# Expert tables side by side: one gather of 8 KB rows per slot, in one ring of twelve buffers

## The chip, the cores and the metric

The kernel runs on one Trainium2 chip with all 8 cores. Each core works alone on 128 of the 1024 tokens; nothing is exchanged between cores, but all of them read from the chip's memory at once. A core has TensorE (PE, matrix products; its weight loads are listed as PEld), VectorE (DVE), ScalarE (ACT), GpSimd (POOL), SyncE (SP, which here only issues transfers) and 16 DMA engines that move data between memory (HBM) and the on-chip buffer. The metric is the device time in microseconds (us) of the slowest core; the figure given is the median of three runs.

## The reference

The block is a token mixer (a gated recurrence and a sliding-window attention) followed by a retrieval layer of experts that are single neurons. Only the second is touched. For each token it does this:

```
q = (ht @ wq).reshape(T, PEER_HEADS, PEER_DKEY)            # 8 heads
s1, s2 = scores of the two halves of q against 128 subkeys each
v1, i1 = lax.top_k(s1, 16);  v2, i2 = lax.top_k(s2, 16)
cand = (v1[..., :, None] + v2[..., None, :]).reshape(T, PEER_HEADS, 256)
sc, ci = lax.top_k(cand, 16)
idx = e1 * 128 + e2                                        # a row of 16384
gates = softmax(sc)
act = gelu(einsum('td,thkd->thk', xb, u[ib]))
y   = einsum('thk,thkd->td', act * gates, v[ib])
```

So each token fetches 8 x 16 = 128 rows of `u` and the same 128 rows of `v`, each of 1024 float32 values (4 KB). The result is `x + y`, normalised. For 128 tokens of a core that is 128 x 128 x 2 x 4 KB = 134.2 MB out of two tables of 64 MB.

## The kernel before

The function `mixer` computes the first part and ends near 190 us; `experts` does the rest. In both, each engine has its own hand-written program, and the engines meet at semaphores. The tokens of a core are the 128 partitions.

A **slot** is one of the 128 expert choices of all tokens together: head `h = slot // 16`, place `k = slot % 16`. One indirect DMA issued by POOL (a gather, line 989) fetches for a slot the row of `u` (or `v`) that each of the 128 tokens has chosen: 128 rows of 4 KB, 0.5 MB. The chosen row numbers are in the tile `rows`.

What happens to a slot:

- POOL gathers its `u` row into one of six buffers `u[slot % 6]`. It may do so once the dot product of slot - 6 is done (semaphore `dot`).
- DVE multiplies it with the normalised token and sums (line 1140, result in `dots`). This is called a dot below.
- After four dots (a set, `SET = 4`), ACT applies Gelu (line 1205), multiplies with the four gates (line 1210, `wts`) and builds for each slot a diagonal matrix of the weights (line 1217, `diag`).
- POOL gathers the `v` row into one of six buffers `vr[slot % 6]`, once the product of slot - 6 has been read by PE (semaphore `vd`).
- PE multiplies the diagonal matrix with the `v` row and adds it up in PSUM (line 1276: two halves of 512 columns, four entries of the trace per slot). The last two slots, 126 and 127 (`ON_PE = 126`), are added by DVE instead (line 1149).

POOL goes through sets of four: four gathers of `u` of set n, then four gathers of `v` of set n - 1. The transfers run in the order of issue on one queue.

Between the dots of head h, DVE also chooses the experts of head h + 1: `choose(h + 1, n)` for n = 0 to 15, two steps after each dot with k = 0 to 6 and one after k = 7 and k = 8. Step 14 writes `rows` of the next head, for which POOL waits before that head's first gather. Step 15 (line 1117 on) waits for an exponential of ACT (semaphore `gx`), which stands in ACT's program behind the diagonal matrices of the head's first set and behind a score product of PE (line 1245), which in turn stands behind PE's products of that set. For the first head, `choose_first` does all steps ahead of the first dot, and frees the first eight slots early.

The end is: the last products, `add_to_x` (line 1014) for both halves, the sum of squares on ACT, a normalisation factor, and two halves of output through SP.

The buffers of the rings are places that the mixer no longer needs: `wb`, `uring` and `vring`.

## Time and profile before

| | before |
|---|---|
| median of 3 runs (lowest to highest) | 657.37 us (653.95 to 658.12) |
| span of the profiled execution, slowest core (core 7) | 655.9 us |
| spans of the eight cores | 646.6 to 655.9 us |
| PE busy | 477.3 us (73%) |
| DVE busy | 384.1 us (59%) |
| POOL busy | 337.7 us (51%) |
| ACT busy | 194.1 us (30%) |
| read from memory per core | 171.13 MB |

The profile is that of one execution on its slowest core. The share of busy time is an average over the whole span; the mixer and the expert part have different limits, so each must be read by itself. The share of the DMA engines is the mean over the core's 16. "Idle before" an instruction is put down to whatever released it last; "issue" means that nothing in the trace explains the wait.

### The profile page before, as it was taken

The page shows a single profiled execution, that of the slowest core. Times are in us where ns is not written, and L with a number is a line of the kernel's source. Part 1 is how long each engine was busy: PE and PEld are TensorE (multiplying, and loading weights), DVE is VectorE, ACT ScalarE, POOL GpSimd, SP SyncE. Part 2 cuts the span into 40 slices and gives each one's busy share as a digit, 9 for nine tenths or more (in the row PEclk, how much of TensorE's full clock was granted, in tenths as well). Part 3 has the DMA queues.
Part 4 walks back from the last instruction along what each step waited for, and adds up shares of the span by engine and source line. Part 5 has one row for each costly group of instructions (what it writes and reads, how often), then busy time and mean ns, then how long its engine had stood idle before and what let it go on. Part 6 is the DMA issues. An engine that isn't in the chain of part 4 may idle for free.

```text
span 655.9 us, 5332 instructions; the slowest of 8 cores (646.6 to 655.9 us)
## 1 busy us (share of the span) xinstructions
PE 477.3 (73%) x1624; PEld 277.4 (42%) x1624; DVE 384.1 (59%) x813; ACT 194.1 (30%) x473; POOL 337.7 (51%) x278
## 2 busy tenths in 40 slices
PE   0899999799998067586686686867756676785655
PEld 0678778587747023243243242324323322331222
DVE  4987689988827844555464474455555446444333
ACT  3646754234311224015014104201501413211221
POOL 2333734510001767655756875855674577668631
PEclk9999999699999578787898878978878797789888
DMA  8695432006992999999999999999999899999982
GB/s 278 201 325 172 143 120 90 32 1 236 273 326 68 299 321 316 314 334 271 307 330 327 311 321 329 301 317 323 293 315 320 247 301 324 330 324 331 336 287 99
DMA packets 44555, 172.01 MB, mean 262 GB/s; under 512 B 5360, under 2 KB 6768, under 8 KB 42864
## 3 DMA queue, kind: packets, MB, share of 16 engines
q0 software_dynamic: 36864, 134.23, 63.9%
q1 hardware_dynamic: 7664, 37.44, 17.4%
q8 instruction: 13, 0.21, 0.1%
q14 instruction: 14, 0.11, 0.0%
HBM read 171.13 MB, written 0.52 MB: 262 GB/s over the span
## 4 chain that ended last, share of the span: by engine, by line
PE 19%; DMA 19%; POOL 13%; issue 8%; another core or an unknown queue 5%; ACT 4%; DVE 2%; DVEq 0%; POOLq 0%; ACTq 0%
PE ps L1276 15%; DMA uring<-peer_v,e_rows 9%; DMA vring<-peer_v,e_rows 8%; POOL wb L989 6%; POOL vring L989 4%; POOL uring L989 3%; PE ps L1237 2%; DMA wb<-peer_u,e_rows 2%; ACT L1187 1%; PE ps L1252 1%; ACT e_wts L1210 1%; ACT e_diag L1217 1%; ACT e_ss L1182 1%; PE ps L1245 0%
## 5 line engine op out<-in xcount | busy, mean ns | idle before, releaser
L1276 PE MATMUL ps<-uring,e_diag 128*128 128x512 f32 x336 | 183.4, 700 | 82.7 <-DMA uring<-peer_v,e_rows 33.2
L1140 DVE SCALAR_TENSOR_TENSOR e_junk<-wb,e_h 128x1024 f32<-128x1024 f32 x86 | 104.9, 1227 | 100.2 <-DMA wb<-peer_u,e_rows 88.9
L989 POOL DMA_INDIRECT wb<-peer_u,e_rows x86 | 98.5, 1145 | 106.2 <-DVE e_rows L1066 65.6
L1276 PEld LDWEIGHTS ps<-uring,e_diag 128*128 128x128 f32 x336 | 74.1, 228 | 185.1 <-issue 145.2
L1276 PE MATMUL ps<-vring,e_diag 128*128 128x512 f32 x168 | 94.4, 714 | 59.5 <-DMA vring<-peer_v,e_rows 39.9
L989 POOL DMA_INDIRECT uring<-peer_v,e_rows x84 | 87.9, 1046 | 54.9 <-PE ps L1276 32.7
L1276 PEld LDWEIGHTS ps<-vring,e_diag 128*128 128x128 f32 x168 | 37.9, 232 | 111.5 <-issue 97.2
L1140 DVE SCALAR_TENSOR_TENSOR e_junk<-vring,e_h 128x1024 f32<-128x1024 f32 x42 | 51.5, 1230 | 51.2 <-DMA vring<-peer_u,e_rows 31.7
L989 POOL DMA_INDIRECT vring<-peer_v,e_rows x44 | 48.3, 1097 | 36.6 <-PE ps L1276 23.9
L989 POOL DMA_INDIRECT vring<-peer_u,e_rows x42 | 47.0, 1118 | 18.1 <-issue 11.4
L728 PE MATMUL ps<-m_wa_hi,m_xhi 128*128 128x512 f32 x112 | 45.7, 408 | 0.3 <-DVE m_ez L333 0.3
L728 PE MATMUL ps<-m_wa_hi,m_xlo 128*128 128x512 f32 x112 | 44.5, 398 | 0.0
L728 PE MATMUL ps<-wa_lo,m_xhi 128*128 128x512 f32 x112 | 44.5, 397 | 0.0
L1176 ACT COPY e_qT<-ps 128x256 f32<-128x256 f32 x8 | 3.0, 370 | 139.9 <-PE ps L1237 110.1
L1205 ACT ACTIVATE e_acts<-e_dots 128x4 f32<-128x4 f32 x32 | 6.6, 206 | 119.7 <-DVE e_junk L1140 105.0
L1217 ACT ACTIVATE e_diag<-ident,e_wts 128x128 f32<-128x128 f32 x126 | 40.5, 390 | 2.3 <-PE ps L1276 1.2
L272 POOL TENSOR_TENSOR m_xraw<-m_xraw,m_g1c 128x1024 f32<-128x1024 f32 x7 | 17.3, 2471 | 41.4 <-DMA m_xraw<-xT 41.4
L277 POOL TENSOR_TENSOR m_xlo<-m_xraw,m_xhi 128x1024 fp32r<-128x1024 f32 x7 | 19.9, 2838 | 26.8 <-ACT m_xhi L559 26.8
L284 POOL TENSOR_TENSOR wb_lo<-wb,m_wb_hi 128x2048 fp32r<-128x2048 f32 x4 | 18.8, 4727 | 20.7 <-ACT m_wb_hi L553 20.7
L1210 ACT ACTIVATE e_wts<-e_gates,e_acts 128x1 f32<-128x1 f32 x128 | 27.2, 283 | 1.0
L1117 DVE TENSOR_REDUCE e_zsum<-e_gates 128x1 f32<-128x16 f32 x8 | 1.4, 169 | 39.3 <-ACT e_gates L1187 39.3
L728 PEld LDWEIGHTS ps<-m_wa_hi,m_xhi 128*128 128x128 f32 x112 | 21.5, 192 | 5.6 <-issue 0.9
(234 smaller groups left out, 680.3 us busy)
## 6 DMA issues: line engine op xcount, KB each, us to landing
wout<-w_out SPq DMA_DIRECT2D x1, 4096.0 KB, 14.5
wa<-w_query SPq DMA_DIRECT2D x2, 2048.0 KB, 12.5
m_xraw<-xT SPq DMA_DIRECT2D x7, 512.0 KB, 8.1
m_xst<-x SPq DMA_DIRECT2D x7, 512.0 KB, 4.0
wa<-w_z SPq DMA_DIRECT2D x2, 1024.0 KB, 10.0
wa<-w_i SPq DMA_DIRECT2D x2, 1024.0 KB, 16.1
wb<-w_swq SPq DMA_DIRECT2D x1, 2048.0 KB, 9.7
wb<-w_q SPq DMA_DIRECT2D x1, 2048.0 KB, 14.7
```

Of the source, the lines that this page charges most:

```text
L272: nc.gpsimd.tensor_tensor(xraw[:], xraw[:], g1c[:].unsqueeze(2).broadcast_to([P, DC, P]), ALU.mult).then_inc(S["xs"], 1)
L277: nc.gpsimd.tensor_tensor(xlo[:, j % 2], xraw[:], xhi[:, j % 2].bitcast(F32), ALU.subtract).then_inc(S["xlo"], 1)
L284: nc.gpsimd.tensor_tensor(stream_lo[1][:, cs], stream[1][:, cs], wb_hi[:, cs].bitcast(F32), ALU.subtract).then_inc(S[part + "_lo"], 1)
L728: done = mm(out, xv[:, c, :], wv[:, c, :], start=(c == 0 and m == 0), stop=(c == DC - 1 and m == 2))
L989: pool.indirect_dma_start(ring[s % RING], None, table, bass.IndirectOffsetOnAxis(ap=at, axis=0)).then_inc(landed[s % RING], 16)
L1140: v.scalar_tensor_tensor(junk[:, slot % 2], u[slot % RING], 1.0, h2[:], ALU.mult, ALU.mult, accum_out=dots[:, slot:slot + 1]).then_inc(S[" ...
L1182: f(ss[:, h], bank(B_S + h % 2)[:, 0:2 * P].rearrange("p (n t) -> p n t", n=2), ACT.Copy, scale=stat[:, 3, 0:1]).then_inc(S["ss_sb"], 1)
L1205: s.step(f(acts[:, at], dots[:, at], ACT.Gelu))
L1210: done = s.mark(f(wts[:, slot:slot + 1], gates[:, h, k:k + 1], ACT.Copy, scale=acts[:, slot:slot + 1]))
L1217: f(diag[:, slot % DIAGS], ident[:], ACT.Copy, scale=wts[:, slot:slot + 1]).then_inc(S["diag"], 1)
L1237: done = mm(bank(B_Q + h % 2)[:, n * P:(n + 1) * P], w[:, c, at:at + P], hT[:, c, :], start=(c == 0), stop=(c == DC - 1))
L1276: done = mm(bank(B_Y + half), diag[:, slot % DIAGS], vr[slot % RING][:, HALVES[half]], start=(slot == 0), stop=(slot == ON_PE - 1))
```

## The change

On the host, the two tables are laid side by side as one table `peer_uv` of 16384 rows of 8 KB. One gather per slot fetches both rows (128 rows of 8 KB, 1 MB) into one buffer of a ring of twelve; `u` and `vr` become the first and second half of each buffer. There are 128 gathers in place of 256. A buffer is free again when PE has read its `v` half (semaphore `vd`), 12 slots back; the wait for `dot` is gone from POOL, and PE and the last two additions of DVE have no wait of their own for `v`. The ring takes in `wout`, and two places in `wb` which hold the first query weights until the second head's queries are done, hence the wait at `LATE` (slot 10). DVE chooses the next head's experts with three steps after each dot of k = 0 to 4 and the last after k = 5.

```diff
-        RING, DIAGS, SET = 6, 8, 4
+        RING, DIAGS, SET = 12, 8, 4
...
-        u, vr = rings[:RING], rings[RING:2 * RING]
+        u, vr = [r[:, 0:D] for r in rings], [r[:, D:2 * D] for r in rings]
...
-            def gather(s, table, ring, landed, used):
+            def gather(s):
 
                 if s >= RING:
-                    pool.wait_ge(used, s - RING + 1)
+                    pool.wait_ge(S["vd"], s - RING + 1)
+                elif s == LATE:
+                    pool.wait_ge(S["q_ps"], 2)
                 at = rows[:, s // TOPK, s % TOPK:s % TOPK + 1]
-                pool.indirect_dma_start(ring[s % RING], None, table, bass.IndirectOffsetOnAxis(ap=at, axis=0)).then_inc(landed[s % RING], 16)
-
-
-            for n in range(NHK // SET + 1):
-                if n < NHK // SET:
-
-                    if n == 0:
-                        pool.wait_ge(S["rows"], 1)
-                    elif n == TOPK // SET // 2:
-                        pool.wait_ge(S["rows"], 2)
-                    elif n % (TOPK // SET) == 0:
-                        pool.wait_ge(S["rows"], n // (TOPK // SET) + 2)
-                    for s in range(n * SET, (n + 1) * SET):
-                        gather(s, a["peer_u"], u, u_in, S["dot"])
-                if n > 0:
-                    for s in range((n - 1) * SET, n * SET):
-                        gather(s, a["peer_v"], vr, v_in, S["vd"])
+                pool.indirect_dma_start(rings[s % RING], None, a["peer_uv"],
+                                        bass.IndirectOffsetOnAxis(ap=at, axis=0)).then_inc(uv_in[s % RING], 16)
+
+            for s in range(NHK):
+                if s == 0:
+                    pool.wait_ge(S["rows"], 1)
+                elif s == TOPK // 2:
+                    pool.wait_ge(S["rows"], 2)
+                elif s % TOPK == 0:
+                    pool.wait_ge(S["rows"], s // TOPK + 2)
+                gather(s)
...
-                dve.wait_ge(u_in[slot % RING], 16 * (slot // RING) + 16)
+                dve.wait_ge(uv_in[slot % RING], 16 * (slot // RING) + 16)
...
-                if h + 1 < PH and k <= 8:
-                    for n in {7: (14,), 8: (15,)}.get(k, (2 * k, 2 * k + 1)):
+                if h + 1 < PH and k <= 5:
+                    for n in range(3 * k, min(3 * k + 3, 16)):
                         choose(h + 1, n)
...
-                dve.wait_ge(v_in[slot % RING], 16 * (slot // RING) + 16)
...
-                    pe.wait_ge(v_in[slot % RING], 16 * (slot // RING) + 16)
...
-    for n in ("peer_u", "peer_v"):
-        shared[n] = arr(n)[0]
+    shared["peer_uv"] = np.concatenate([arr("peer_u")[0], arr("peer_v")[0]], 1)
```

Two places show how the order moves. The first is POOL's program at the start of the expert part; `wb`, `vring`, `uring` and `wout` are buffers of the rings, `e_rows` the chosen rows, `e_dot` and `e_vd` the semaphores of finished dots and of buffers read by PE. Before:

```order
L989 DMA wb<-peer_u,e_rows 128x1024 [waits e_rows]
L989 DMA wb<-peer_u,e_rows 128x1024 x3
L989 DMA vring<-peer_u,e_rows 128x1024 x2
L989 DMA wb<-peer_u,e_rows 128x1024 [waits e_dot] x2
L989 DMA vring<-peer_v,e_rows 128x1024 x2
L989 DMA uring<-peer_v,e_rows 128x1024 x2
L989 DMA wb<-peer_u,e_rows 128x1024 [waits e_dot,e_rows]
L989 DMA wb<-peer_u,e_rows 128x1024 [waits e_dot]
L989 DMA vring<-peer_u,e_rows 128x1024 [waits e_dot] x2
L989 DMA uring<-peer_v,e_rows 128x1024 x2
L989 DMA vring<-peer_v,e_rows 128x1024 [waits e_vd] x2
```

And now:

```order
L990 DMA wb<-peer_uv,e_rows 128x2048 [waits e_rows]
L990 DMA wb<-peer_uv,e_rows 128x2048
L990 DMA vring<-peer_uv,e_rows 128x2048 x2
L990 DMA uring<-peer_uv,e_rows 128x2048 x2
L990 DMA wout<-peer_uv,e_rows 128x2048 x2
L990 DMA wout<-peer_uv,e_rows 128x2048 [waits e_rows]
L990 DMA wout<-peer_uv,e_rows 128x2048
L990 DMA wb<-peer_uv,e_rows 128x2048 [waits e_q_ps]
L990 DMA wb<-peer_uv,e_rows 128x2048
L990 DMA wb<-peer_uv,e_rows 128x2048 [waits e_vd] x2
L990 DMA vring<-peer_uv,e_rows 128x2048 [waits e_vd] x2
L990 DMA uring<-peer_uv,e_rows 128x2048 [waits e_vd,e_rows]
```

Before, the seventh gather of 0.5 MB waits for a dot, and from then on waits for `dot` and `vd` alternate on one engine; now twelve gathers of 1 MB have no wait for a buffer, and all later ones wait for `vd` alone.

The second place is DVE's program in the first head, from the last steps of choosing on; the 128x1024 instruction is the dot. Before:

```order
L1140 SCALAR_TENSOR_TENSOR e_junk,e_dots<-vring,e_h 128x1024 [waits e_dot,e_u_in5,e_dve_steps]
L1055 CAST e_c12f<-e_c 128x32
L1057 TENSOR_TENSOR e_onehot<-e_c12f,e_iota 128x512 [waits e_dve_steps]
L1140 SCALAR_TENSOR_TENSOR e_junk,e_dots<-wb,e_h 128x1024 [waits e_dot,e_u_in0,e_dve_steps]
L1060 TENSOR_TENSOR e_onehot<-e_onehot,e_i12f 128x512
L1063 TENSOR_REDUCE e_e<-e_onehot 128x32 [waits e_dve_steps]
L1140 SCALAR_TENSOR_TENSOR e_junk,e_dots<-wb,e_h 128x1024 [waits e_dot,e_u_in1,e_dve_steps]
L1065 SCALAR_TENSOR_TENSOR e_rowf<-e_e 128x16
L1066 CAST e_rows<-e_rowf 128x16 [waits e_dve_steps]
L1140 SCALAR_TENSOR_TENSOR e_junk,e_dots<-wb,e_h 128x1024 [waits e_dot,e_u_in2]
L1117 TENSOR_REDUCE e_zsum<-e_gates 128x1 [waits e_gx]
```

And now:

```order
L1135 SCALAR_TENSOR_TENSOR e_junk,e_dots<-uring,e_h 128x1024 [waits e_dot,e_uv_in4,e_dve_steps]
L1055 TENSOR_TENSOR e_onehot<-e_onehot,e_i12f 128x512
L1058 TENSOR_REDUCE e_e<-e_onehot 128x32 [waits e_dve_steps]
L1060 SCALAR_TENSOR_TENSOR e_rowf<-e_e 128x16 [waits e_dve_steps]
L1061 CAST e_rows<-e_rowf 128x16 [waits e_dve_steps]
L1135 SCALAR_TENSOR_TENSOR e_junk,e_dots<-uring,e_h 128x1024 [waits e_dot,e_uv_in5]
L1112 TENSOR_REDUCE e_zsum<-e_gates 128x1 [waits e_gx]
```

`rows` of the next head is written after the dot of slot 4 instead of slot 7, and the wait for `gx` stands behind the dot of slot 5 instead of slot 8.

## Rows read from the trace of the kernel before

**Rows 1.** Page, part 2: busy share of the DMA engines in 40 slices, tenths.
```profile
DMA  8695432006992999999999999999999899999982
```
**Rows 2.** Page, part 3: queue, packets, MB, share of 16 engines over the span.
```profile
q0 software_dynamic: 36864, 134.23, 63.9%
q1 hardware_dynamic: 7664, 37.44, 17.4%
```
**Rows 3.** Windows of core 7: length, busy of PE, PEld, DVE, ACT, POOL, clock, DMA, GB/s.
```profile
180.00:195.00 15.00, 13.93 (x47) 6.61 (x46) 4.53 (x13) 2.87 (x13) 0.00 (x0) 1.00 0.98 313
225.00:625.00 400.00, 277.71 (x656) 127.50 (x657) 201.62 (x486) 95.96 (x310) 264.96 (x242) 0.84 0.98 314
635.00:640.00 5.00, 4.68 (x6) 2.13 (x7) 0.00 (x0) 2.19 (x5) 0.66 (x1) 0.50 0.47 186
640.00:645.00 5.00, 5.00 (x12) 2.12 (x12) 1.10 (x1) 0.00 (x0) 1.21 (x2) 0.95 0.55 166
```
**Rows 4.** Windows of cores 3 and 5, same columns.
```profile
core 3: us, PE busy (x) PEld busy (x) DVE busy (x) ACT busy (x) POOL busy (x), PEclk, DMA share, GB/s
180.00:195.00 15.00, 13.21 (x56) 7.32 (x55) 6.81 (x17) 2.95 (x14) 0.00 (x0) 1.00 0.98 331
225.00:625.00 400.00, 276.81 (x657) 126.28 (x658) 206.15 (x498) 96.03 (x311) 270.42 (x244) 0.85 0.99 319
...
core 5: us, PE busy (x) PEld busy (x) DVE busy (x) ACT busy (x) POOL busy (x), PEclk, DMA share, GB/s
...
180.00:195.00 15.00, 13.93 (x45) 6.62 (x44) 4.02 (x12) 2.86 (x13) 0.00 (x0) 1.00 0.97 302
225.00:625.00 400.00, 281.54 (x656) 129.13 (x657) 200.45 (x482) 94.42 (x304) 265.64 (x241) 0.84 0.98 315
```
**Rows 5.** DMA view of core 7, 180 to 190 us: packets and their sizes.
```profile
DMA packets 229, 3.23 MB, mean 323 GB/s; under 512 B 32, under 2 KB 32, under 8 KB 32
```
**Rows 6.** Timeline of core 7, first gather: start us, us, engine, what, idle before.
```profile
210.98 1.11 POOL L989 DMA_INDIRECT wb<-peer_u,e_rows  x1 [65.65 <-DVE e_rows L1066]
```
**Rows 7.** Page, part 5: the dots in `wb` buffers.
```profile
L1140 DVE SCALAR_TENSOR_TENSOR e_junk<-wb,e_h 128x1024 f32<-128x1024 f32 x86 | 104.9, 1227 | 100.2 <-DMA wb<-peer_u,e_rows 88.9
```
**Rows 8.** Waits of core 7, 215 to 646 us: total, times, longest us.
```profile
DVE e_zsum L1117 <- ACT e_gates L1187: 39.3, 7, 9.5
POOL uring L989 <- PE ps L1276: 32.7, 19, 7.6
```
**Rows 9.** Timeline, two sets on PE with different idle times before them.
```profile
609.03 5.74 PE L1276 MATMUL ps<-uring,e_diag 128*128 128x512 f32 x8 [6.87 <-DMA uring<-peer_v,e_rows]
...
621.51 7.11 PE L1276 MATMUL ps<-uring,e_diag 128*128 128x512 f32 x16 [3.31 <-DMA uring<-peer_v,e_rows]
```
**Rows 10.** Timeline of core 7, the end.
```profile
628.89 0.93 POOL L989 DMA_INDIRECT uring<-peer_v,e_rows  x1 [0.71 <-PE ps L1276]
...
634.13 0.21 ACT L1205 ACTIVATE e_acts<-e_dots 128x4 f32<-128x4 f32 x1 [10.35 <-DVE e_junk L1140]
634.37 0.85 ACT L1210 ACTIVATE e_wts<-e_gates,e_acts 128x1 f32<-128x1 f32 x4
...
635.32 6.25 PE L1276 MATMUL ps<-vring,e_diag 128*128 128x512 f32 x8 [6.70 <-DMA vring<-peer_v,e_rows]
635.34 0.69 ACT L1217 ACTIVATE e_diag<-ident,e_wts 128x128 f32<-128x128 f32 x2
...
639.34 0.94 POOL L989 DMA_INDIRECT vring<-peer_v,e_rows  x1 [9.52 <-PE ps L1276]
...
641.40 7.03 PE L1276 MATMUL ps<-uring,e_diag 128*128 128x512 f32 x16
...
646.77 1.28 DVE L1149 SCALAR_TENSOR_TENSOR xown<-vring,e_wts,xown 128x1024 f32<-128x1024 f32 x1 [1.59 <-DMA vring<-peer_v,e_rows]
...
648.09 1.28 DVE L1014 TENSOR_TENSOR xown<-xown,ps 128x512 f32<-128x512 f32 x2
```

More of the change, by code:

```diff
@@ L915, in _, with experts @@
             window_half_out(7, D // HW * (DC - HG))
-def experts(nc, a, ident, xown, mixT, quarters, rings, wout, ps, hand):
+def experts(nc, a, ident, xown, mixT, quarters, rings, LATE, wout, ps, hand):
     with ExitStack() as ctx:
@@ L960, in experts @@
         HALVES = [slice(half * HW, (half + 1) * HW) for half in range(2)]
-        u_in = [sem(f"u_in{n}") for n in range(RING)]
-        v_in = [sem(f"v_in{n}") for n in range(RING)]
+        uv_in = [sem(f"uv_in{n}") for n in range(RING)]
         names = "out_ps x1 ss ms rs h2 xT_ps hT q_ps qT s_ps ss_sb sx gx rows gates dot diag wts vd y fin".split()
@@ L1310, in build @@
         quarters = [wb[:, streamed:].rearrange("p (c n) -> p c n", c=DC), wa[:, 0], wa[:, 1], wq3[:]]
-        rings = [wb[:, n * D:(n + 1) * D] for n in range(streamed // D)] + [more[:, n, :] for more in (vring, uring) for n in range(4)]
+        pairs = [wb[:, n * 2 * D:(n + 1) * 2 * D] for n in range(streamed // (2 * D))]
+        for held, width in ((vring, 4), (uring, 4), (wout, DC)):
+            pairs += [held[:, n:n + 2, :].rearrange("p n d -> p (n d)") for n in range(0, width, 2)]
+        late = len(pairs)
+        pairs += [wb[:, streamed + n * 2 * D:streamed + (n + 1) * 2 * D] for n in range(streamed // (2 * D))]
         mixer(nc, a, ident, xown, mixT, wa, wa_lo, wb, wb_lo, quarters, wout, ps, hand)
-        experts(nc, a, ident, xown, mixT, quarters, rings, wout, ps, hand)
+        experts(nc, a, ident, xown, mixT, quarters, pairs, late, wout, ps, hand)
 def lay_out(inputs):
```

## The prediction

> **What bounds the kernel now.** I read the strip of the DMA engines first. From the slice in which the experts begin almost every digit is 9 [rows 1], although DVE and POOL are busy for about half of the time and PE for 70% (201.62, 264.96 and 277.71 of 400 us, [rows 3]). The queue that POOL feeds moves 134.23 MB and keeps the 16 engines busy for 63.9% of the span [rows 2]: 0.639 x 655.9 = 419.1 us. The first gather is issued at 210.98 [rows 6] and the last lands just before the addition at 646.77 that waits for it [rows 10]: 435.7 us. So the expert part is the time of the transfers, 419.1 us, plus 16.6 us in which they don't run, plus 9.3 us from the last landing to the end at 655.9.
>
> Where are the 16.6 us? Some 2 us are the first issue (1.11 us, rows 6) and its way to the engines (an estimate: as much again). Between 225 and 625 us the share is 0.98 [rows 3], so some 8 us are lost in small pieces. The rest lies at the end: 0.47 and 0.55 in the two windows from 635 to 645 us [rows 3]. Rows 10 show why: `v` has six buffers, so the gathers of slots 126 and 127 wait for PE to read slots 120 and 121, and POOL stands idle for 9.52 us up to 639.34.
>
> **What the change does, step by step.**
>
> *Bytes and packets.* The bytes stay. 134.23 MB in 36864 packets [rows 2] are 32768 rows of 4 KB and 256 x 16 small ones; afterwards it is 16384 rows of 8 KB and half as many small ones, if a row stays one packet. What does a larger packet cost? No row shows one of 8 KB in a gather. The nearest are the query weights before the experts: 3.23 MB in 229 packets of which 197 are of 8 KB or more, 16 KB in the mean [rows 5]. In the window 180 to 195 us, with all cores loading, core 7 moves 313 GB/s at a share of 0.98, so 319 at a full share; core 3 331 / 0.98 = 338; core 5 302 / 0.97 = 311. The 4 KB gathers of the same cores give 314 / 0.98 = 320, 319 / 0.99 = 322 and 315 / 0.98 = 321 [rows 3, 4]. So packets four times as large move 5% faster on one core, 3% slower on another and the same on the third, in the mean 323 against 321. I take the price of a byte as unchanged: 0 us, between -21 us (419 x 5%) and +13 us (419 x 3%).
>
> The Trainium skill's page "HBM Reference" (Specifications) gives a core about 358 GB/s while both cores of a pair stream; 134.23 MB at that rate would be 375 us instead of 419, an estimate from that page. The trace shows 311 to 338 with packets of either size, so the page's figure isn't reached by the large ones either.
>
> *POOL.* 128 gathers fewer. The queue is full while POOL is busy for two thirds, so this gives nothing by itself. The cover is the queue; without it, it would be 128 x 1.2 us.
>
> *Idle time of the DMA engines.* Now a buffer is held from issue until PE has read it. A slot takes 419.1 / 128 = 3.27 us. Take a set whose last row lands at time 0. The dot ends at 1.3 [rows 7], Gelu and weights take 1.1 us, the first diagonal 0.35 [rows 10], PE reads the first slot in 4 x 0.44 = 1.8 us at the full clock (641.40: 16 entries in 7.03 us) or 3.1 at the low one (635.32: 8 in 6.25). So the buffer is free at 5 to 7 us, and with issue and way the next transfer is ready at 7 to 9. At time 0 the eight slots behind it are already issued, 26 us of transfers. That leaves 17 us. Once per head, the wait for `gx` comes between: today it stops DVE seven times for 39.3 us, 9.5 at most [rows 8]. It moves from the ninth dot to the sixth, nearer to what releases it (a whole set through ACT and PE), so 6 to 9 us each time. And three choosing steps per slot: DVE is busy 201.62 us in 400, of which 400 / 3.27 = 122 dots of 1.3 us make 159; the other 43 us over 7.6 heads are 5.6 us per head, 16 steps of 0.35 us, with gaps between dependent ones perhaps 0.6. A dot and three steps fit in 3.27 us. So in the worst set 17 - 9 = 8 us remain, and behind `gx` are two dots to catch up (2.5 us). POOL's wait for PE (32.7 us for `uring` alone, rows 8) will then be long and harmless, since the queue stays full. I expect a share of 0.99 to 1.0 throughout. What can't go is the spread between the 16 engines: a row set is there when the slowest engine is done. I have no row for it; the bounds are 0 and the 8 us that are lost today between 225 and 625, and I take the middle, 4 us. So idle time falls from 16.6 to 2 + 4 = 6: **-10.6 us** (bounds -14.6 and -6.6).
>
> *The end.* Today the last `u` row comes long before the last `v` row, so dots, Gelu and weights are done at 635.2, and after the last landing (646.7) there is one addition of 1.28 us, which PE's last product (641.40 + 7.03 = 648.4) outlasts by little; then 7.8 us from 648.09 to the end. Now `u` and `v` of slot 127 land together, and behind them stand: dot 1.3, Gelu and weights 1.2, two diagonals 0.7, and PE's products of slots 124 and 125, 8 entries. These take 3.5 us at the full clock; the DVE additions of 126 and 127 (2.6 us) run beside them. Whether the clock is high depends on PE's pause before. A set that began after a pause of 3.31 us ran at 0.44 us per entry, one after 6.87 us took 5.74 us for 8 [rows 9]. The set of slots 120 to 123 starts some 9.6 us before the last landing and takes 7.1 to 9.4, so the pause is 3.4 to 5.7 us: I take the middle of 3.5 and 5.7, 4.6. Sum: 1.3 + 1.2 + 0.7 + 4.6 + 7.8 = 15.6 us, against 9.3 today: **+6.3 us** (5.2 to 7.4).
>
> *The start.* Slots 0 to 9 are issued without any wait, 10 and 11 after queries that are done by then; the first dot comes later by half a gather, 1.6 us, behind a full queue: 0.
>
> **Sum**: 655.9 - 10.6 + 6.3 = 651.6 us for core 7. Others have less idle time to lose. Core 3 (its span is 652.4) has a share of 0.99 between 225 and 625 us [rows 4], 4 us less idle there than core 7, so I give it a gain of 6.6 us where core 7 has 10.6: 652.4 - 6.6 + 6.3 = 652.1. Over eight cores the slowest ends at about 652.5, half a microsecond being left for chance. The median of the runs shown lies 1.5 us above the profiled span: **654 us**, 0.5% less than 657.4.
>
> **Rivals.**
>
> *Large rows move faster* (0.2). For it: core 3's 338 GB/s [rows 4], 5% above its gathers. Against it: core 5 and 7. At half to all of that gain, 10 to 21 us: 654 - 14 = 640 us. The Trainium skill's page "DMA: Bandwidth & Descriptors" (Rules for kernel authors) asks for at least 1 MiB per DMA, and each gather grows from 0.5 to 1 MiB; it counts some 2 us of fixed cost per DMA. By that the change should give much. The trace shows gathers issued back to back at a share of 0.98, where a fixed cost is hidden.
>
> *The single ring starves the queue* (0.14), which ends slower. Place: the set behind the wait for `gx`, once in each of seven heads. POOL stands in one line for `vd`; if DVE's stop and the spread of the engines together exceed the 17 us above, the fast engines run dry. For it: today's longest stop of 9.5 us [rows 8], and that each buffer is now held some 7 us beyond its landing. Against it: 8 us of slack remain. It decides from 1.5 us of idle per head (654 + 10.5 = 664.5, over 1% slower); at 3 us per head it is 654 + 21 = 675 us.
>
> *The idle time isn't the ring's* (0.13). If the 8 us in the middle are engine spread and gaps between packets, they stay, and only the end's pause goes: 654 + 4 = 658, no change.
>
> **How the numbers follow.** The forecast's own case has 0.53, 647 to 660 (idle -4 to +4, clock of the end, +-3 for the price of a byte). 1% is about what a measurement of this kernel can tell from no change: the borders are 650.8 and 663.9. Faster: 0.19 from the large rows and 0.16 of the forecast's case. Same: 0.36 of the forecast's case, 0.1 of the idle time that stays, 0.01 of the large rows. Slower: 0.14 from starving, 0.01 and 0.03 from the others' ends. The range leaves out the better half of the large rows and most of the starving: 641 to 664.
>
> **What would show it.** Queue of POOL: half the packets and a busy time near 419 us (near 400: large rows are cheaper). DMA share between 225 and 625 of 0.99 or more, and no dip ahead of the last landing. The first dot near 217, waits of POOL for PE in all sets, the wait at the `gx` step 6 to 9 us each. From the last landing to the end 15 to 17 us. The prediction is wrong if the queue's busy time changes by over 2%, or if the DMA strip shows a dip per head.

## The result and the profile after

| | before | after |
|---|---|---|
| median (lowest to highest) | 657.5 us (653.95 to 658.12), 4 runs | 634.16 us (633.07 to 646.84), 4 runs |
| ratio to before, 95% interval | | 0.9635 (0.9588 to 0.9682) |
| span of the slowest core | 655.9 us (core 7) | 631.3 us (core 0) |
| span of core 7 | 655.9 us | 627.7 us |

The kernel became 3.6% faster. Any of these kernels has some executions a few per cent slower, with the cores of one die at a lower clock (646.84 above is one), and the ratios and their intervals leave these out, so they can differ from the quotient of two medians. The forecast was 654.0 us in a range of 641 to 664: the time lies 7 us below the range. "Faster" had a chance of 0.35, and the rival "large rows move faster" (640 us) one of 0.2.

Page of after: the span, busy time of the engines (part 1), the DMA rows of part 2 and the two queues of part 3 (they answer to [rows 1, 2]):

```profile
span 631.3 us, 5075 instructions; the slowest of 8 cores (625.4 to 631.3 us)
...
PE 472.4 (75%) x1624; PEld 277.9 (44%) x1624; DVE 383.1 (61%) x813; ACT 194.0 (31%) x473; POOL 196.4 (31%) x150
...
DMA  8896435000997399999999999999999999999980
GB/s 216 279 272 211 136 99 166 1 33 10 319 323 250 116 317 344 341 344 346 318 341 342 341 345 339 327 337 341 338 346 337 328 340 340 341 343 336 338 321 33
...
q0 software_dynamic: 18432, 134.23, 62.3%
q1 hardware_dynamic: 7664, 37.44, 18.9%
```

The strip has only nines from the first gather to the last, without a dip per head. POOL's queue is busy for 0.623 x 631.3 = 393.3 us for the same 134.23 MB; on the eight cores it is 392 to 394 us, where before it was 415 to 420. That is 23 to 27 us or some 6% less, three times the 2% from which the prediction called itself wrong.

Core 7 can be compared with itself. Its queue in the DMA view, and the first gather, first dot, last dot and last products in its timeline (first number the start, second the length):

```profile
q0 software_dynamic: 18432, 134.23, 62.6%
```

```profile
210.43 1.11 POOL L990 DMA_INDIRECT wb<-peer_uv,e_rows  x1 [63.26 <-DVE e_rows L1061]
...
216.06 1.23 DVE L1135 SCALAR_TENSOR_TENSOR e_junk<-wb,e_h 128x1024 f32<-128x1024 f32 x1 [0.91 <-DMA wb<-peer_uv,e_rows]
...
612.43 1.23 DVE L1135 SCALAR_TENSOR_TENSOR e_junk<-wout,e_h 128x1024 f32<-128x1024 f32 x1 [1.26 <-DMA wout<-peer_uv,e_rows]
614.86 2.60 DVE L1143 SCALAR_TENSOR_TENSOR xown<-wout,e_wts,xown 128x1024 f32<-128x1024 f32 x2 [1.20 <-ACTq L1207]
615.36 5.28 PE L1269 MATMUL ps<-uring,e_diag 128*128 128x512 f32 x8 [5.37 <-ACT e_diag L1211]
619.88 1.48 DVE L1009 TENSOR_TENSOR xown<-xown,ps 128x512 f32<-128x512 f32 x2 [2.42 <-PE ps L1269]
```

The queue is busy for 0.626 x 627.7 = 392.9 us. From the first issue at 210.43 to the last landing just before 612.43 it is 402.0 us, so 9.1 us are idle; from there to the end at 627.7 it is 15.3 us. (612.43 is when the dot that waits for the row begins; from 610 to 612.4 the engines have a share of 0.05.)

| core 7 | before | after | difference | forecast |
|---|---|---|---|---|
| first issue at | 211.0 | 210.4 | -0.5 | 0 |
| queue busy | 419.1 | 392.9 | **-26.2** | 0 (-21 to +13) |
| issue to landing, queue not busy | 16.6 | 9.1 | -7.5 | -10.6 (-14.6 to -6.6) |
| last landing to the end | 9.3 | 15.3 | +6.0 | +6.3 (5.2 to 7.4) |
| span | 655.9 | 627.7 | -28.2 | -4.3 |

One term carries the miss: the price of a byte. The experiments ask where it comes from, and after that whether the ring, the steps of choosing and the end do what was said of them.

Two windows of core 0 after: the weight loads ahead of the experts, and the middle of the expert part (columns as in [rows 3]); then, from its waits between 215 and 640 us, the `gx` step and POOL's wait for a buffer, which answer to [rows 8]:

```profile
180.00:195.00 15.00, 13.83 (x51) 7.22 (x52) 5.14 (x16) 2.81 (x13) 0.00 (x0) 1.00 1.00 328
225.00:600.00 375.00, 270.71 (x656) 125.80 (x657) 205.43 (x496) 93.68 (x302) 132.75 (x119) 0.84 0.99 339
```

```profile
POOL wb L990 <- PE ps L1269: 78.5, 31, 10.5
POOL uring L990 <- PE ps L1269: 68.0, 16, 10.5
POOL wout L990 <- PE ps L1269: 67.6, 33, 10.5
...
DVE e_zsum L1112 <- ACT e_gates L1181: 46.7, 7, 9.6
```

The middle runs at 339 / 0.99 = 342 GB/s at a full share; on the eight cores it is 338 or 339 at 0.99. Before, it was 320 to 322 on the cores shown [rows 3, 4], and 319 to 324 on all eight. The weight loads move 328 at 1.00 here, slower than the gathers that follow them, and at a full share 311 to 341 from core to core, before (311 to 338) as after. They were my measure of "large packets", and they were a wrong one.

### The profile page after: what moved, and what is told of

Same layout as the page of the kernel before. It is cut to its first block, busy times and chain, and to the rows that moved or that the text cites. A ratio compares the mean times of both kernels' runs of the same rounds, so it can differ in the third digit from the quotient of the medians.

```text
span 631.3 us, 5075 instructions; the slowest of 8 cores (625.4 to 631.3 us)
## 1 busy us (share of the span) xinstructions
PE 472.4 (75%) x1624; PEld 277.9 (44%) x1624; DVE 383.1 (61%) x813; ACT 194.0 (31%) x473; POOL 196.4 (31%) x150
## 3 DMA queue, kind: packets, MB, share of 16 engines
q0 software_dynamic: 18432, 134.23, 62.3%
## 4 chain that ended last, share of the span: by engine, by line
DMA 33%; PE 25%; ACT 4%; issue 4%; DVE 2%; POOL 1%; DVEq 0%; POOLq 0%; ACTq 0%
PE ps L1269 20%; DMA wout<-peer_uv,e_rows 19%; DMA vring<-peer_uv,e_rows 10%; DMA wb<-peer_uv,e_rows 4%; PE ps L1231 3%; ACT e_wts L1204 2%; PE ps L1246 1%; ACT e_diag L1211 1%; DVE e_junk L1135 1%; ACT e_acts L1199 1%; POOL wout L990 0%; POOL wb L990 0%; ACT e_junk L1161 0%; DVE xown L1009 0%; ACT L1181 0%
## 5 line engine op out<-in xcount | busy, mean ns | idle before, releaser
L1269 PE MATMUL ps<-wb,e_diag 128*128 128x512 f32 x168 | 89.6, 686 | 54.4 <-ACT e_diag L1211 54.4
L1269 PE MATMUL ps<-wout,e_diag 128*128 128x512 f32 x160 | 86.3, 692 | 29.3 <-ACT e_diag L1211 29.3
L990 POOL DMA_INDIRECT wb<-peer_uv,e_rows x42 | 48.3, 1149 | 149.4 <-PE ps L1269 78.5
L1269 PE MATMUL ps<-uring,e_diag 128*128 128x512 f32 x88 | 56.7, 803 | 39.3 <-ACT e_diag L1211 39.3
L1269 PEld LDWEIGHTS ps<-wb,e_diag 128*128 128x128 f32 x168 | 36.3, 221 | 103.4 <-ACT e_diag L1211 59.8
L1135 DVE SCALAR_TENSOR_TENSOR e_junk<-wb,e_h 128x1024 f32<-128x1024 f32 x42 | 51.1, 1226 | 45.8 <-DMA wb<-peer_uv,e_rows 45.5
L1135 DVE SCALAR_TENSOR_TENSOR e_junk<-wout,e_h 128x1024 f32<-128x1024 f32 x42 | 51.0, 1224 | 42.5 <-DMA wout<-peer_uv,e_rows 42.0
L990 POOL DMA_INDIRECT wout<-peer_uv,e_rows x42 | 43.9, 1045 | 70.4 <-PE ps L1269 67.6
L1269 PEld LDWEIGHTS ps<-uring,e_diag 128*128 128x128 f32 x88 | 22.0, 261 | 70.9 <-ACT e_diag L1211 44.2
L990 POOL DMA_INDIRECT uring<-peer_uv,e_rows x22 | 26.2, 1193 | 72.0 <-PE ps L1269 68.0
L1269 PE MATMUL ps<-vring,e_diag 128*128 128x512 f32 x88 | 39.6, 592 | 0.0
L1112 DVE TENSOR_REDUCE e_zsum<-e_gates 128x1 f32<-128x16 f32 x8 | 1.4, 169 | 46.7 <-ACT e_gates L1181 46.7
```

The costliest lines, as they stand in the source:

```text
L990: pool.indirect_dma_start(rings[s % RING], None, a["peer_uv"], bass.IndirectOffsetOnAxis(ap=at, axis=0)).then_inc(uv_in[s % RING], 16)
L1112: s.step(v.reduce_sum(zsum[:, 0:1], gates[:, h, :], AX_X))
L1135: v.scalar_tensor_tensor(junk[:, slot % 2], u[slot % RING], 1.0, h2[:], ALU.mult, ALU.mult, accum_out=dots[:, slot:slot + 1]).then_inc(S[" ...
L1269: done = mm(bank(B_Y + half), diag[:, slot % DIAGS], vr[slot % RING][:, HALVES[half]], start=(slot == 0), stop=(slot == ON_PE - 1))
```

## The experiments

"Before" is the kernel before on the same chip. Rates are GB/s divided by the DMA share in the window from 225 to 600 us; 134.23 MB at 320, 332 and 341 GB/s are 419, 404 and 394 us. All edits are to the changed kernel.

### Is it the larger row? Two gathers of 4 KB again

**two_tables**: the ring of twelve and the whole schedule stay, but each slot is fetched by two gathers from two tables.

```diff
-                pool.indirect_dma_start(rings[s % RING], None, a["peer_uv"], ...
+                for part, table in enumerate((a["peer_u"], a["peer_v"])):
+                    pool.indirect_dma_start(rings[s % RING][:, part * D:(part + 1) * D], None, table, ...
```

> The changed kernel with one part undone: u and v stay two tables, and each slot is fetched by two gathers of 4 KB rows into the same pair of buffers of the same ring of twelve, with the same choosing schedule and the same end. Theory A (the larger row makes the byte cheaper): the queue's busy time goes back from 393 to about 419 us, the 4 KB packets take what they took before, and the time is 634 + 26 = about 660 us. Theory B (the deeper ring and the simpler order keep the queue running, packet size is worth little): 634 to 640 us, queue busy near 400. If both share it, 645 to 650 us.

Measured: 685.76 us, ratio 1.0251 (1.0137 to 1.0365) to before (664.74). Window of core 1, then of core 5, the slowest:

```profile
225.00:600.00 375.00, 263.23 (x622) 121.72 (x623) 197.37 (x483) 89.09 (x284) 260.66 (x233) 0.81 0.98 320
...
225.00:600.00 375.00, 237.57 (x589) 114.31 (x590) 186.77 (x480) 84.67 (x266) 229.06 (x216) 0.77 0.92 300
```

And core 0's queue, whose span is 665.2 us:

```profile
q0 software_dynamic: 36864, 134.23, 63.4%
```

At a full share the two windows give 326 or 327 GB/s, and the eight cores 318 to 332, with the middle at 322: near before and not near 342. Core 0's queue is busy for 0.634 x 665.2 = 422 us, as long as before. The large row, then, and not the ring, brings the speed. The time is 25 us above what theory A said, because there is idle time too that neither theory had: core 5 has a share of 0.92. POOL is busy 260.66 us with 233 gathers on core 1, 1.12 us each, so two take at least 2.2 of a slot's 3.3 us, and POOL would catch up slowly after a wait for PE. hw_tables below bears on this.

**two_halves**: also two gathers, but both from the joint table (viewed as 32768 rows of 4 KB, index doubled), so that the second fetches the neighbour of what the first fetched.

> As two_tables, but u and v of an expert lie side by side in memory as in the change; the two halves of an 8 KB row are fetched by two gathers of 4 KB, one right after the other. Tells the neighbourhood in memory from the size of the packet. If neighbourhood is what pays: like the changed kernel, 634 to 642 us, queue busy 393 to 400. If the packet size (or the number of gathers) is what pays: like two_tables, about 660 us, queue busy about 419.

Measured: 662.04 to 681.68 us in four runs, too scattered for a ratio. Window of core 0:

```profile
225.00:600.00 375.00, 265.81 (x638) 122.71 (x639) 198.31 (x478) 91.33 (x293) 274.29 (x239) 0.83 0.99 324
```

327 GB/s, and 321 to 333 on the eight cores with the middle at 326, against 322 in two_tables; core 0's queue is busy for 0.636 x 648.2 = 412 us. Lying side by side is worth a few us as long as the pieces are fetched apart, not the 26 of the change.

**rows16k**: rows of 16 KB, 64 gathers of 2 MB, a ring of six buffers of the same total size.

> The changed kernel with rows of 16 KB: the same bytes in 64 gathers of 2 MB, each for two slots at once, a ring of six. The row numbers are computed as 63 e1 + e2 so that they fit the 8192 wide rows, so the experts are not the reference's. Theory A in its strong form (each doubling of the row makes the byte cheaper by 6%): queue busy 393 x 0.94 = about 370 us, 612 us. In its weak form (a fixed part per packet that 8 KB has already halved: 26 us from 4 to 8 KB, 13 from 8 to 16): queue busy 380 us, 622 us. If 8 KB is all there is to gain, as the 16 KB packets of the query weights suggest: 634 to 638 us.

Measured: 640.41 us, ratio 0.9555 (0.9451 to 0.966). Window of core 5, the slowest:

```profile
225.00:600.00 375.00, 270.40 (x649) 125.20 (x650) 201.09 (x497) 93.56 (x302) 64.05 (x58) 0.83 0.99 334
```

334 / 0.99 = 337 there, 339 to 343 on the others: no more than with 8 KB. The gain ends at 8 KB.

**same**: the changed kernel once more, beside seq8k, ring8 and tail.

> The changed kernel once more, as the level on this chip for the three others. 0.96 to 0.97 of the kernel before, queue busy 393 us, 8 KB packets at 383 ns.

Measured: 639.5 us, ratio 0.967 (0.954 to 0.98) to before (672.45): the result stands on another chip.

### Packet, number of transfers, or order in memory?

Four things change together from before to after: the size of a piece, the number of transfers, who fetches what next to what, and POOL's load. These kernels keep the engines' work and replace the choice of rows: token p of slot s gets row 128 s + p.

**seq8k**: gathers of 8 KB as in the changed kernel, rows in order.

> The changed kernel, but token p of slot s fetches row 128 s + p of the joined table, in place of the chosen experts (the choosing runs all the same, and its result is thrown away): each gather reads 1 MB that lies in one piece, like the loads of the query weights from which I had taken the price of large packets. If the piece's order in memory made those loads slow (all engines near each other in memory), the 8 KB packets now take about 390 to 410 ns and the queue is busy 400 to 420 us: 641 to 661 us. If the order doesn't matter: 383 ns, 393 us, like the changed kernel. If neighbourhood helps: less than 375 ns.

Measured: 637.89 us, ratio 0.9661 (0.9525 to 0.9797); same in the same comparison 0.967. Window of core 5:

```profile
225.00:600.00 375.00, 267.92 (x648) 124.37 (x648) 206.34 (x507) 93.60 (x300) 136.83 (x125) 0.84 1.00 341
```

340 or 341 GB/s on all cores, as in the changed kernel. For rows of 8 KB order doesn't matter.

**hw8k**: the same rows by plain loads from SyncE, POOL idle.

```diff
-                pool.indirect_dma_start(rings[s % RING], None, a["peer_uv"], ...
+                sp.dma_start(rings[s % RING], a["peer_uv"][s * P:(s + 1) * P, :]).then_inc(uv_in[s % RING], 16)
```

> As seq8k (token p of slot s takes row 128 s + p; the chosen experts are not used), but the transfers are issued by SP as plain loads in place of POOL's gathers, with the same waits and the same ring. Plain loads are what I took the price of a large packet from (319 to 323 GB/s at a full share). If a plain load is slower by itself: packets above 395 ns, queue busy 405 us or more. If they are as fast as the gathers (383 ns, 393 us), then those loads were slowed by what ran beside them, and they were no measure for the gathers.

Measured: 636.53 us, ratio 0.96 (0.9515 to 0.9685). Window of core 5:

```profile
225.00:600.00 375.00, 272.44 (x659) 126.22 (x660) 204.01 (x497) 93.79 (x302) 0.00 (x0) 0.85 1.00 339
```

339 to 342 GB/s on the eight cores. Plain loads of 8 KB pieces are as fast as the gathers, so my rate for large packets in the window 180 to 195 us fell short because of that stretch and not because of plain loads. In hw8k itself the eight cores move 299 to 327 GB/s at a full share in those 15 us and 339 to 342 later. What slows and scatters them there stays open.

**hw4k** and **hw2k**: the same 128 plain loads of 1 MB, but the piece that lies together in memory is 4 or 2 KB.

```diff
-    sp.dma_start(rings[s % RING], a["peer_uv"][s * P:(s + 1) * P, :])
+    sp.dma_start(rings[s % RING].rearrange("p (t d) -> p t d", t=2), a["peer_uv"][:, s * P:(s + 1) * P, :].rearrange("t p d -> p t d"))
```

> As hw8k (rows in order, plain loads issued by SP, 128 transfers of 1 MB, the same ring and waits), but the table is laid out so that each transfer reads two pieces of 4 KB per token from two places: the packets are of 4 KB, the number and size of the transfers is that of the change. If the packet's size is the cause: 4 KB packets at 200 to 204 ns, the transfers busy 19 to 26 us more than in hw8k (393), 650 to 662 us. If 256 transfers in place of 128 are the cause: 191 ns per packet, as hw8k, 636 us.

> The same with four pieces of 2 KB per token. If each packet carries a fixed part beside the price of its bytes (from 8 to 4 KB: 2 x 202.5 - 383 = 22 ns for one packet more, 9 ns of it seen in undisturbed packets), two more packets per 8 KB cost 44 ns: 8 KB take 449 ns, the transfers are busy 460 us, 705 us. If only pieces below 8 KB as such are slow (4 and 2 KB alike): 405 ns, 415 us, 658 us.

Measured: hw4k 641.8 us, ratio 0.9698 (0.9622 to 0.9773); hw2k 674.55 us, ratio 1.0186 (1.0072 to 1.0301). Windows of core 5 of hw4k and of core 6 of hw2k:

```profile
225.00:600.00 375.00, 266.04 (x648) 122.91 (x648) 200.79 (x485) 92.30 (x298) 0.00 (x0) 0.84 1.00 332
```

```profile
225.00:600.00 375.00, 260.54 (x608) 120.46 (x609) 190.90 (x472) 86.66 (x275) 0.00 (x0) 0.80 0.99 308
```

So pieces of 8, 4 and 2 KB give about 340, 332 and 313 GB/s, some 395, 404 and 429 us of queue time. The step from 8 to 4 KB is worth some 10 us, not the 24 that lie between the gathers. With 2 KB it is 34 us more than with 8, between the two expectations of hw2k (67 and 22), of which neither was right. Half the effect was still without a cause, and two more kernels were made for it.

**seq4k**: two_tables with the rows in order. **hw_tables**: hw4k as 256 plain loads of 0.5 MB from the two tables.

> The run two_tables once more, with the same 256 gathers of 4 KB rows from two tables, but token p of slot s reads row 128 s + p, so the rows lie in order; the output is not the reference's. Open is why 4 KB rows fetched by gathers keep a queue busy for 415 to 419 us, while plain loads with pieces of the same size (hw4k) took 403 to 406. Rival A, order: scattered 4 KB rows cost more than rows in order; then the queue is busy for about 405 us and a packet takes 196 to 197 ns. Rival B, gathers: what costs is the gathers themselves or their number; then it stays at 415 to 419 us and 201 to 203 ns. The time is 683 us, give or take 10, by B, up to 12 us less by A; the queue's busy time decides.

> The run hw4k once more, as plain loads by SyncE, but from two tables with a transfer of its own for each half of a buffer: 256 transfers of 0.5 MB with rows of 4 KB in order; the output is not the reference's. Rival A, number of transfers: twice as many transfers of half the size cost what hw4k did not show; then a packet takes 201 to 203 ns, the stage is busy for about 417 us, and the time is near 653 us. Rival B, gathers: only transfers that POOL generates cost more; then it stays at 196 to 197 ns, 403 to 406 us, and the time near 641 us.

Measured: seq4k 665.0 us against 669.58 of before, no ratio; hw_tables 651.79 us, ratio 0.9663 (0.9575 to 0.9751). The window of core 0 of seq4k with its queue, the window of its core 7, then the window of core 7 of hw_tables:

```profile
225.00:600.00 375.00, 279.03 (x648) 127.90 (x648) 200.98 (x483) 92.18 (x298) 283.47 (x243) 0.80 1.00 332
```

```profile
q0 software_dynamic: 36864, 134.23, 63.5%
```

```profile
225.00:600.00 375.00, 244.53 (x616) 116.00 (x616) 193.21 (x488) 87.42 (x276) 246.89 (x224) 0.80 0.94 312
```

```profile
225.00:600.00 375.00, 274.51 (x637) 126.55 (x638) 202.61 (x503) 92.85 (x295) 0.00 (x0) 0.79 1.00 330
```

256 gathers of 4 KB in order reach 332 GB/s, like the plain loads; so the gathers themselves and their number cost the queue nothing, and hw_tables (330 to 332) says the same of plain loads. Core 0's queue is busy for 0.635 x 638.0 = 405 us in seq4k, and 422 us in two_tables, where only the row numbers differ. The Trainium skill's page "DMA: Bandwidth & Descriptors" (Rules for kernel authors) asks for at least 1 MiB per transfer where bandwidth is to be at its highest. Of transfers queued behind each other that has no effect here: 0.5 and 1 MB move 331 and 332 GB/s in hw_tables and hw4k.

The price of a byte thus has two parts. Scattered rows of 4 KB cost 14 to 17 us more than the rows of 4 KB of the ordered kernels (419 and 422 against 405), and at 8 KB this part is gone; the smaller piece costs another 10 to 12 (404 against 394 by the rates, 405 against 393 by the queues). One thing is not separated: in the ordered kernels all cores also read the same rows at nearly the same time, so "scattered" may mean the order within a core or that the cores read different rows. Nor does any run show why such rows of 4 KB are slower.

seq4k shows too that a faster byte isn't enough. Its cores 5 and 7 have a share of 0.94, and the time is hardly below before. What the 256 gathers lose is idle time, as in two_tables. hw_tables moves the same 256 pieces of 0.5 MB in the same order from the same tables through the same ring, issued by SyncE: all eight cores have a share of 1.00 or 1.01, and it takes 651.79 us on the same chip. So the idle time comes with the 256 gathers from POOL in this ring, and not with the number of transfers. (Before, 256 gathers in another order lost less: a share of 0.98 or 0.99.) Which part of POOL's work it is, the 1.1 us of each gather or what it does around it, stays open. (651.79 us is 10 more than hw4k, but before is 7 us slower on that chip too; the ratios are 0.9663 and 0.9698.)

### How much ring is needed

**ring6** and **ring8**: `RING = 6` and `RING = 8` instead of 12.

> The changed kernel with a ring of six buffers of 8 KB, so 6 MB in place of 12 and as much memory as the two rings of before held together. A set of four is held until PE has read it, so only two slots (6 us of transfers) are behind the last row of a set, while release takes 7 to 9 us. Theory A: packets stay as cheap as with twelve (383 ns mean, queue busy about 393 us), but the engines idle 2 to 5 us per set of four, 31 sets, so 60 to 150 us more: 700 to 780 us. Theory B (the cheap packets come from many gathers in flight): queue busy time per byte goes back to that of before as well, 419 us.

> The changed kernel with a ring of eight buffers: four slots (12.3 us at 3.07 us each) lie behind a set when its last row lands. The ring of six had 6.1 us behind it and idled 164 us, 5.3 us per set of four, so a set needs 11.4 us of cover in the mean. Then eight idle only where the wait for the exponential lengthens a set: 2 to 6 us in seven heads, 15 to 45 us in all: 650 to 680 us. If instead the release time were the 7 to 9 us of my prediction, eight would lose at most 1 to 4 us per head: 640 to 660 us.

Measured: ring6 766.56 us, ratio 1.1515 (1.1431 to 1.1599); ring8 666.47 us, ratio 1.0057 (0.999 to 1.0123). Strip and queue, window, and first gather and last dot of ring6, then strip and queue of ring8:

```profile
DMA  8685240069757767656667765767775667775671
...
q0 software_dynamic: 18432, 134.23, 47.6%
```

```profile
225.00:600.00 375.00, 229.26 (x536) 106.92 (x536) 161.97 (x410) 72.73 (x227) 85.06 (x88) 0.76 0.69 254
```

```profile
216.53 1.11 POOL L990 DMA_INDIRECT wb<-peer_uv,e_rows  x1 [68.34 <-DVE e_rows L1061]
...
748.08 1.23 DVE L1135 SCALAR_TENSOR_TENSOR e_junk<-wb,e_h 128x1024 f32<-128x1024 f32 x1 [1.58 <-DMA wb<-peer_uv,e_rows]
```

```profile
DMA  8786424104992797997999799899799979999991
...
q0 software_dynamic: 18432, 134.23, 59.7%
```

In ring6 the queue is busy for 0.476 x 763.9 = 363.6 us of the 748.1 - 216.5 = 531.6 us from the first issue to the last landing: 168 us without a transfer, some 5.3 us for each of 32 sets. Two buffers stand behind a set, and in this run a buffer takes 363.6 / 128 = 2.84 us, so a set needs 5.7 + 5.3 = 11.0 us from landing until its first buffer brings a transfer (the 11.4 of ring8's expectation took 3.07 us, the price with twelve). I had worked out 7 to 9. It is a mean with PE at a lower clock (0.76 against 0.84), so with a full queue it may be somewhat less.

In ring8 the cover of four buffers (12.3 us) suffices in a plain set, and the dips (sevens in the strip) come singly, about one per head. On core 4, the slowest, two ends of the `gx` wait and the windows some 5 us behind them:

```profile
302.55 0.17 DVE L1112 TENSOR_REDUCE e_zsum<-e_gates 128x1 f32<-128x16 f32 x1 [9.06 <-ACT e_gates L1181]
...
357.11 0.17 DVE L1112 TENSOR_REDUCE e_zsum<-e_gates 128x1 f32<-128x16 f32 x1 [9.32 <-ACT e_gates L1181]
```

```profile
308.00:314.00 6.00, 6.00 (x11) 2.44 (x10) 2.13 (x4) 2.33 (x9) 1.37 (x2) 0.65 0.22 49
362.00:368.00 6.00, 6.00 (x9) 2.37 (x9) 2.70 (x6) 2.09 (x9) 1.39 (x1) 0.60 0.43 131
```

That is the place which the rival "the single ring starves the queue" named. With twelve the cover is 8 x 3.07 = 24.6 us, some 13 more than the 11, and the longest `gx` wait takes 9.6 of them on core 0 and 10.7 at most on the eight cores: enough, by less than I thought.

**choose_old**: the steps of choosing as before, two per dot up to k = 6.

```diff
-                if h + 1 < PH and k <= 5:
-                    for n in range(3 * k, min(3 * k + 3, 16)):
+                if h + 1 < PH and k <= 8:
+                    for n in {7: (14,), 8: (15,)}.get(k, (2 * k, 2 * k + 1)):
```

> The changed kernel with the choosing steps back where they were (two after each dot, the wait for the exponential after k = 8). Since POOL always has eight slots issued behind a finished set, the time of the rows and of that wait should not matter: same as the changed kernel, 0 to 3 us, no dip in the DMA share. If the earlier schedule is what keeps POOL fed: a dip per head, 5 us or more each, 35 us in all.

Measured: 646.46 us (634.58 to 652.32, four runs), ratio 0.9785 (0.9684 to 0.9887). In its profile the slowest core has a span of 632.8 us, and its waits and queue read:

```profile
DVE e_zsum L1112 <- ACT e_gates L1181: 3.2, 4, 1.3
```

```profile
q0 software_dynamic: 18432, 134.23, 62.5%
```

The `gx` wait falls from 46.7 to 3.2 us in total and nothing is gained: 0.625 x 632.8 = 395.5 us of queue time, the same strip of nines. The wait is wholly covered. The four runs scatter over 18 us and the profiled one, 634.58 us, is at the level of the changed kernel, so they don't show whether the old steps cost anything.

### The end

**tail** and, with more rounds, **tail_again**: the last set is cut up. ACT treats slots 124 and 125, 126, and 127 apart; DVE adds slot 126 ahead of dot 127 and the sum of PE ahead of the last addition, which goes in halves.

> The changed kernel with a shorter end: the last set of four is cut into slots 124 and 125 for PE, then 126 and 127 by themselves for Gelu and weights; 126 is added before the dot of 127, PE's sum before 127, and 127 in two halves that release the squares. From the last landing to the first squares: dot 1.3, then PE's sum 1.3, then half an addition 0.7, so about 3.5 us where the changed kernel has 8.3. If the end is as my sum has it, 4 to 5 us less than the changed kernel on the same chip (0.7% of 634). If PE's products of 124 and 125 still end later (low clock), 2 to 3 us. If the end hides behind the output's transfer or another core's state, 0.

> The kernel with the shorter end once more, beside choose_old on the same chip. In its first run it was 638.4 against 639.5 us, 3.4 us shorter from the last landing to the end (12.0 against 15.4), 1.1 us in the medians. Expected: 1 to 4 us less than choose_old.

Measured: tail 638.37 us, ratio 0.9654 (0.9511 to 0.9796), beside 639.5 for the unchanged kernel; tail_again 638.79 us, no ratio. Timeline of tail's core 6, which ends at 635.1:

```profile
622.75 3.60 PE L1277 MATMUL ps<-uring,e_diag 128*128 128x512 f32 x8
...
623.20 1.23 DVE L1141 SCALAR_TENSOR_TENSOR e_junk<-wout,e_h 128x1024 f32<-128x1024 f32 x1
...
625.53 0.69 DVE L1149 TENSOR_TENSOR xown<-xown,ps 128x512 f32<-128x512 f32 x1 [1.10 <-PE ps L1277]
...
627.11 1.42 DVE L1132 SCALAR_TENSOR_TENSOR xown<-wout,e_wts,xown 128x512 f32<-128x512 f32 x2
```

PE's last products now begin ahead of the last dot and run at the full clock (8 in 3.60 us instead of 5.28), and from the last dot to the end it is 11.9 us instead of the 15.3 of core 7 above. These 3.4 us are too much to claim. The last dot now starts straight behind the addition of slot 126, without a wait for its row, so the row landed some time (at most 1.3 us) earlier; and in the changed kernel the stretch goes by PE's clock in the last products, which differs from core to core:

```profile
615.35 5.40 PE L1269 MATMUL ps<-uring,e_diag 128*128 128x512 f32 x8 [2.05 <-ACT e_diag L1211]
```

```profile
618.31 3.70 PE L1269 MATMUL ps<-uring,e_diag 128*128 128x512 f32 x8 [3.08 <-ACT e_diag L1211]
```

These are cores 3 and 4 of the changed kernel. Where the eight products take 5.3 to 5.4 us (cores 0, 3, 5 and 7) it is 15.3 to 15.8 us from the last dot to the end, where they take 3.70 it is 13.7 or 13.8. The eight cores' mean is 14.6 us, that of tail 12.1 with the earlier landing not counted in, which leaves some 1.2 to 2.5 us. In the medians it is 1.1 us, within their scatter, so as a gain of the whole it isn't established. tail_again adds nothing to that, since the run beside it, choose_old, scatters by more.

### Gathers that fill half of the partitions

**two_lots**: each slot is fetched by two gathers of 64 rows of 8 KB, for partitions 0 to 63 and 64 to 127. It was to show what the number of gathers costs with the row kept.

```diff
+                for half in range(2):
+                    ps, k = slice(half * P // 2, (half + 1) * P // 2), (s ^ half) % TOPK
+                    at = rows[0:P // 2, s // TOPK, k:k + 1]
+                    pool.indirect_dma_start(rings[s % RING][ps], None, a["peer_uv"], ...
```

> The changed kernel with 256 gathers again, but of 8 KB rows: each slot is fetched by two gathers of 64 rows, one for tokens 0 to 63 and one for 64 to 127 (row numbers have to stand at partition 0, so both use those of tokens 0 to 63, the second those of the neighbouring slot; the experts of half of the tokens are not the reference's). Bytes, ring and packets are those of the change, the number of gathers and their size (0.5 MB) those of before. If the packet's size is the cause: 383 ns, queue busy 393 to 395 us, 632 to 642 us. If the number of gathers is: queue busy about 419 and 655 us or more. POOL's busy time tells apart what a gather costs it: 140 us more if it goes by the gather, none if it goes by the row.

Measured: 839.13 us (799.39 to 854.06), no ratio. The runs scatter by 7%, so only the size of the effect counts. Window of core 6:

```profile
225.00:600.00 375.00, 199.11 (x452) 91.93 (x452) 141.72 (x350) 63.09 (x198) 179.06 (x173) 0.73 1.02 225
```

The engines are never idle and move 225 GB/s (223 to 246 on the eight cores). As a test of the number of gathers it failed, since another limit took over; seq4k answered that question for the queue's time.

## Why the prediction missed

*Bound by transfers*: right. Share 0.99 or more throughout, POOL 31% busy, and what the time lost is what the transfers lost. (Before, POOL was busy for two thirds of the time, as the paragraph on POOL has it, and not for "about half".)

*"I take the price of a byte as unchanged: 0 us, between -21 us and +13 us"*: this step failed. It measured -26.2 us on core 7 and -23 to -27 on the eight cores, beyond even the lower bound. The rival "large rows move faster" had the direction, with 10 to 21 us; the larger piece by itself, its mechanism, is worth 10 to 12 of the 26, and the rest was on no list. Two faults lie in the step. First, the bounds came from plain loads of query weights in 15 us ahead of the experts, with other transfers among them; that stretch moves 328 GB/s on core 0 after the change and 311 to 341 from core to core, while gathers of 8 KB move 341 or 342 on every core. It was no measure of large packets in a steady stream. Second, I compared only the size of a packet. Rows of 4 KB spread at random over the tables are slower than rows in order (seq4k, with the reservation made there), and this half of the gain could not be seen in weights that are read in order.

*Idle time, "-10.6 us"*: -7.5 us, within its bounds of -14.6 and -6.6. The pause of POOL ahead of the last landing went: the shares of 0.47 and 0.55 between 635 and 645 us [rows 3] have no counterpart, as core 7 has 0.98 from 600 to 605 us and 0.85 up to 610. 9.1 us of start, small pieces and spread at the last landing stay where I took 6.

*The ring's slack, "17 us"*: some 13 us by ring6, since a set needs 11 us instead of 7 to 9, and since eight slots of the cheaper bytes cover 24.6 us and not 26. The conclusion stood: no dip at the `gx` step, whose wait was 46.7 us in seven stops, 6.7 in the mean and 9.6 at most on core 0 (forecast 6 to 9 each), 10.7 at most on the eight cores.

*The end, "+6.3 us"*: +6.0, in part by luck. PE's eight products took 5.28 us, 0.7 more than the 4.6 that I had taken between the two levels, but DVE's addition began at 619.88, 0.8 us ahead of their end at 620.64, since it needs only the first of their two halves of columns. Nor does the pause before the products settle the clock: they began at the low level after 2.05 us on core 3 (8 in 5.40 us) and ran at the full one after 3.08 us on core 4 (3.70 us).

*POOL and the start*: right, at nothing each; the first dot stands at 216.06 (forecast near 217).

*From core 7 to the median*: the slowest core ended 3.6 us behind core 7 (631.3 against 627.7), where I had 0.9, and the median lies 2.9 us above the profiled span (634.16 against 631.3), where I had 1.5.

Put right, the sum for core 7 is 655.9 - 0.5 - 26.2 - 7.5 + 6.0 = 627.7 us. The Trainium skill's page "HBM Reference" (Specifications) gives a core about 358 GB/s with both of a pair streaming. In steady state 342 or 343 is the most that any kernel here reached with full queues, 4% below it; before it was 10% below. More than half of the distance to that figure, which I had set aside because weight loads didn't reach it either, was room.

## What to carry to other kernels

If a kernel's queue never runs dry and it gathers rows of 4 KB, lay what is fetched together side by side and fetch it with one gather: here 4 to 8 KB gave 6% of the queue's time, somewhat under half for the larger piece and the rest because scattered rows stop costing more; 16 KB gave nothing more. A ring must cover the time from landing to the next transfer (some 11 us here), plus the longest stop of the consumer; count it in microseconds of transfers, not in buffers. A rate is worth comparing only with a stretch of the same kind, long and steady, of random rows against random rows; where there is none, the bound is wide, and the range has to be, too.

## What the runs showed of the hardware

- Gathers that write 64 partitions move 225 GB/s with engines always busy, against 339 with 128 partitions. The Trainium skill's page "SBUF — State Buffer" (Door 1: The DMA port swizzle) has the rate depend on how many of 16 ports the partitions reach, and partitions 0 to 63 reach half of them; the measured ratio is 0.66 rather than a half, with transfers of both halves queued behind each other. Each of these gathers also has only 64 rows, so that the ports are the cause isn't isolated.
- A byte is cheaper in ring6, where all cores pause for a third of the time: 254 GB/s at a share of 0.69, so 368 at a full share, against 342 with full queues. It fits that with all cores streaming part of what a packet takes is waiting for others, but no run lets one core stream alone. ring8 (312 GB/s at 0.92 on core 4, so 339) doesn't show it yet.
- A gather of 128 rows keeps POOL busy for 1.1 us in the mean whatever the row: 264.96 us for 242 with 4 KB [rows 3], 132.75 for 119 with 8 KB, 64.05 for 58 with 16 KB.
